# Loading each weight slab of the tail in two halves, one through SyncE's queue and one through ScalarE's

## The chip, the cores and the metric

The kernel runs on the eight cores of one Trainium2 chip, all of them with the same program. Each core has its own 64 tokens of the 512 to finish; no core waits for another. The time is the device time of the slowest core in microseconds (us). Each core is given its own copy of the inputs.

## The reference

The reference is one decoder layer in float32. The input is normalised and multiplied by a wide input matrix; half of the result goes through a recurrent mixing (RWKV-7), half through an attention with a forget gate (FoX). What follows is the tail, which the change touches:

```python
y = jnp.concatenate([y_rwkv, y_fox], axis=-1)
h = h + y @ w_out[i]
hn = rmsnorm(h, ffn_norm_g[i])
h = h + (jax.nn.silu(hn @ w_gate[i]) * (hn @ w_up[i])) @ w_down[i]
e = rmsnorm(p[i] @ ple_proj[i], ple_norm_g[i])
gate = jax.nn.sigmoid(rmsnorm(h, ple_gate_norm_g[i]) @ ple_gate_w[i] + ple_gate_b[i])
h = h + gate * e
```

The model width is 2048, the inner width of the feed-forward part 5632, and all weights are float32.

## The kernel before, in words

Each core first computes the mixing part for all tokens that its own 64 need (input projection, recurrence, attention), with weights in slabs `w_mix` that are loaded in halves of 512 KB. That part lasts to about 660 us. The tail then multiplies the core's 64 tokens by five weight matrices: `w_out`, `ple_proj`, `w_gate` and `w_up` by turns with `w_down`, and `ple_gate`. Those weights come as 166 slabs of 128 partitions by 2048 float32 (1 MB; a row of 8 KB for each partition, and a slab is one contiguous piece of memory). The list `SLABS` gives their order, and n is a slab's number in it.

A slab goes through four steps, each on its own engine.

- SyncE (SP in the trace) loads it into one of nine buffers (`RING`; eight are called `raw_ring`, the one of every ninth slab is called `raw`). The load of slab n waits on `lo_ready` until slab n-9 has been cut, since it takes that slab's buffer (`load_tail_slab`, line 1433).
- ScalarE (ACT) waits for the load on `slab_landed` and rounds the slab to a shorter float into `w_hi`, `w_hi_more` or `last_hi` (`round_tail_slab`, line 1439, the ACTIVATE of line 1450). This calls for `weights_used` of slab n-4, as there are four places for rounded slabs (`CUT_RING`).
- VectorE (DVE) subtracts the rounded from the loaded slab into `w_lo`, `w_lo_more` or `last_lo` (line 1454); the slab is then cut, and `lo_ready` counts it.
- TensorE (PE) multiplies the tokens by both parts (lines 1470 and 1471) and counts `weights_used`.

ScalarE and VectorE walk the slabs in order of n (`for n in range(N_SLABS + 1)`) and do the other steps of the tail at set places between them: they copy product sums from PSUM, apply SiLU and sigmoid, and twice, behind slabs 17 and 149, turn the sums into the new `h` and its normalised form (`act_residual`, `dve_residual`). Nothing is planned at run time: each engine's order is the order of the code, and the semaphores do the rest. SyncE's queue holds nothing but these loads from slab 9 on, and then the three stores of the output.

The semaphore count `landed_count(n)` is the number that a buffer's landing semaphore must reach for slab n: 16 for each load into that buffer so far, and 16 more for five buffers whose semaphore also served the loads of x.

Of the kernel before, what the change touches and what calls it, by code (L numbers as in the profile page):

```python
# [46 lines left out]
SLAB = 4 * WIDE  # L47
RING = 9
# [61 lines left out]
X_LOADS = range(0, 2), range(2, 4), range(4, 8), range(8, 12), range(12, KT)  # L110
# [35 lines left out]
N_SLABS = len(SLABS)  # L146
# [10 lines left out]
def layer(nc, d):  # L157
# [13 lines left out]
    def S(name):  # L171
        if name not in sems:
            sems[name] = nc.alloc_semaphore(name)
        return sems[name]
# [189 lines left out]
    hi_ready, lo_ready, weights_used = S("hi_ready"), S("lo_ready"), S("weights_used")  # L364
# [1039 lines left out]


    slab_landed = [S(f"input_landed_{i}") for i in range(RING)]
    landed_count = lambda n: 16 * (n // RING + 1) + (16 if n % RING < len(X_LOADS) else 0)
    cut_count = lambda n: 2 * IN_SLABS + n + 1
    flat = lambda t: t[:].rearrange("p s c -> p (s c)")
    def cut_slot(n, first, more, last):  # L1410
# [7 lines left out]
    raw_slot = lambda n: raw_ring[:, GIVEN_UP[n % RING - 1], :] if n % RING else flat(raw)  # L1418

    def slab_source(n):  # L1420
        kind, *where = SLABS[n]
        if kind == "out":
            return d["w_out"][where[0]]
        if kind == "ple":
            return d["ple_proj"][where[0]]
        if kind == "down":
            return d["w_down"][FF_KT * where[0] + where[1]]
        if kind == "ffn":
            return d[("w_gate", "w_up")[where[1]]][where[0], where[2]]
        return d["ple_gate"][2 * where[0] + where[1], where[2]]  # L1430


    def load_tail_slab(sp, n):
        if n >= RING:

            sp.wait_ge(lo_ready, cut_count(n - RING))
        sp.dma_start(raw_slot(n), slab_source(n)).then_inc(slab_landed[n % RING], 16)

    def round_tail_slab(act, n):
        act.wait_ge(slab_landed[n % RING], landed_count(n))  # L1440
        if n == 0:

            act.wait_ge(weights_used, 2 * (IN_SLABS - 2))
        if n == CUT_RING - 1:

            act.wait_ge(S("own_ready"), len(Y_PARTS))
        if n >= CUT_RING:

            act.wait_ge(weights_used, cut_count(n - CUT_RING))
        nc.scalar.activation(hi_slot(n), raw_slot(n), ACT.Copy).then_inc(hi_ready, 1)  # L1450

    def subtract_tail_slab(dve, n):
        dve.wait_ge(hi_ready, cut_count(n))
        nc.vector.tensor_tensor(lo_slot(n), raw_slot(n), hi_slot(n).bitcast(F32), ALU.subtract  # L1454
                                ).then_inc(lo_ready, 1)
# [131 lines left out]
    def act_residual(act, w, slab):  # L1587
        act.wait_ge(weights_used, cut_count(slab))
        for c in (1, 3):
            nc.scalar.activation(sums_stage[:, c, :], psum[c][:], ACT.Copy).then_inc(S("sums_staged_act"), 1)  # L1590
        round_tail_slab(act, slab + 2)
        for k in range(QUARTERS):
            act.wait_ge(S("hn_scaled"), QUARTERS * w + k + 1)
            nc.scalar.activation(hn_hl[:, quarter(k), 0, :], scaled_t[:, quarter(k), :], ACT.Copy
                                 ).then_inc(S("hn_hi_ready"), 1)
            if k == 1:
                round_tail_slab(act, slab + 3)
        nc.scalar.activation(square_t[:], h_t[:], ACT.Square).then_inc(S("h_squared"), 1)
# [207 lines left out]
    with nc.Block() as block:  # L1806

        @block.sync
        def _(sp):
# [100 lines left out]

            sp.wait_ge(lo_ready, 2 * IN_SLABS)
            load_tail_slab(sp, 0)

            for half in range(2):
                sp.wait_ge(S("input_quarter_used"), half + 1)
                for n in (4 * half + 1, 4 * half + 2):
                    load_tail_slab(sp, n)
                sp.wait_ge(weights_used, 2 * IN_SLABS - 1 + half)
                for n in (4 * half + 3, 4 * half + 4):
                    load_tail_slab(sp, n)  # L1920
# [66 lines left out]
        def _(act):  # L1987
# [29 lines left out]
            def group(g, gp):  # L2017
                for s in range(GROUP_SLABS):
                    for kt in range(KT):
                        if g == 0 and (s, kt) == FORGET_LOG_AT:  # L2020
                            act_forget(act)
                        if s < 6:
                            if gp is not None:
                                act_attention(act, s, kt, gp)
                                act_finish(act, s, kt, gp)
                            act_bonus(act, s, kt, g)
                            act_rwkv_prep(act, s, kt, g)
                        else:
                            act_bonus(act, s, kt, g)
                            act_recurrence(act, s, kt, g)  # L2030
                            act_fox_prep(act, s, kt, g)
                        if kt in round_at(s) and slab_of(g, s) + 2 < IN_SLABS:
                            round_slab(act, slab_of(g, s) + 2, halves=(round_at(s).index(kt),))
                        if g == last and (s, kt) == ACT_FIRST_CUT_AT:
                            round_tail_slab(act, 0)
# [270 lines left out]
```

## Time and profile before

| | us |
|---|---|
| median of 3 runs (1186.5 to 1187.51) | 1186.54 |
| the profiled execution's own time | 1193.08 |
| its span on the slowest core (core 1) | 1191.3 |
| spans of the eight cores | 1178.7 to 1191.3 |
| TensorE's busy time on core 1 | 1047.9 |
| VectorE's | 797.2 |
| ScalarE's | 620.9 |
| data moved by DMA on core 1 | 245.24 MB, mean 206 GB/s |

The span runs from the first to the last instruction of a core; 1.8 us of the execution's own time lie around it. The page cuts the span into 40 equal slices of about 30 us, and its rows for DMA read

```profile
DMA  8433542234422244222351899999999999999994
GB/s 248 137 124 102 124 143 79 72 90 107 134 73 62 88 137 121 88 58 94 93 148 55 276 329 344 340 337 347 337 336 345 339 338 342 342 334 344 339 336 153
```

A digit is the mean busy share of the core's 16 DMA engines in tenths, and 9 is 90% or more; the row beneath is what they moved. From slice 23 on, which is the tail, the digits are 9 and the rate stays between 329 and 347 GB/s.

### The profile page before, as it was taken

The page shows a single profiled execution, that of the slowest core. Times are in us where ns is not written, and L with a number is a line of the kernel's source. Part 1 is how long each engine was busy: PE and PEld are TensorE (multiplying, and loading weights), DVE is VectorE, ACT ScalarE, POOL GpSimd, SP SyncE. Part 2 cuts the span into 40 slices and gives each one's busy share as a digit, 9 for nine tenths or more (in the row PEclk, how much of TensorE's full clock was granted, in tenths as well). Part 3 has the DMA queues.
Part 4 walks back from the last instruction along what each step waited for, and adds up shares of the span by engine and source line. Part 5 has one row for each costly group of instructions (what it writes and reads, how often), then busy time and mean ns, then how long its engine had stood idle before and what let it go on. Part 6 is the DMA issues. An engine that isn't in the chain of part 4 may idle for free.

```text
span 1191.3 us, 19612 instructions; the slowest of 8 cores (1178.7 to 1191.3 us)
## 1 busy us (share of the span) xinstructions
PE 1047.9 (88%) x8242; PEld 781.5 (66%) x8242; DVE 797.2 (67%) x1076; ACT 620.9 (52%) x714; POOL 63.6 (5%) x137
## 2 busy tenths in 40 slices
PE   4999999999899999999999999997767767777787
PEld 3867766778667787667877677765544545445475
DVE  4678643567434675346754399898778777777777
ACT  5554233532335433343423485876666666666675
POOL 0101001101011110110100100000000000000000
PEclk8899899999899999998999998999999999999989
DMA  8433542234422244222351899999999999999994
GB/s 248 137 124 102 124 143 79 72 90 107 134 73 62 88 137 121 88 58 94 93 148 55 276 329 344 340 337 347 337 336 345 339 338 342 342 334 344 339 336 153
DMA packets 71393, 245.24 MB, mean 206 GB/s; under 512 B 31589, under 2 KB 33509, under 8 KB 49541
## 3 DMA queue, kind: packets, MB, share of 16 engines
q1 hardware_dynamic: 58506, 243.20, 62.7%
q10 hardware_dynamic: 12800, 0.79, 0.7%
q8 instruction: 65, 1.06, 0.4%
q14 instruction: 22, 0.18, 0.1%
HBM read 240.75 MB, written 3.21 MB: 205 GB/s over the span
## 4 chain that ended last, share of the span: by engine, by line
DMA 33%; PE 32%; DVE 22%; ACT 7%; issue 3%; ACTq 1%; SPq 1%; POOL 0%; DVEq 0%
DMA raw_ring<-w_up 10%; PE bank L405 7%; PE bank L402 7%; PE bank L454 6%; DMA raw_ring<-w_down 6%; DMA raw_ring<-w_gate 6%; PE bank L406 5%; DVE w_lo L1454 5%; DMA raw<-w_mix 3%; DVE last_lo L1454 2%; DVE w_lo_more L1454 2%; DMA raw_ring<-ple_gate 2%; DVE w_lo L397 2%; ACT w_hi L1450 2%; DMA block_t<-keys_scratch 1%
## 5 line engine op out<-in xcount | busy, mean ns | idle before, releaser
L402 PE MATMUL bank<-in_hl,w_hi 128*128 128x512 f32 x544 | 243.7, 448 | 31.3 <-DVE in_hl L2068 15.5
L405 PE MATMUL bank<-in_hl,w_hi 128*128 128x512 f32 x544 | 232.2, 427 | 0.0
L406 PE MATMUL bank<-in_hl,w_lo 128*128 128x512 f32 x544 | 219.3, 403 | 0.0
L1454 DVE TENSOR_TENSOR w_lo<-raw_ring,w_hi 128x2048 fp32r<-128x2048 f32 x73 | 167.1, 2289 | 32.5 <-ACT w_hi L1450 32.4
L1450 ACT ACTIVATE w_hi<-raw_ring 128x2048 fp32r<-128x2048 f32 x73 | 139.4, 1910 | 52.4 <-DMA raw_ring<-w_down 19.0
L402 PEld LDWEIGHTS bank<-in_hl,w_hi 128*128 128x128 f32 x544 | 105.4, 194 | 82.8 <-issue 13.5
L405 PEld LDWEIGHTS bank<-in_hl,w_hi 128*128 128x128 f32 x544 | 105.5, 194 | 30.7 <-issue 7.0
L1470 PE MATMUL bank<-w_hi,hn_hl 128*128 128x512 f32 x208 | 89.4, 430 | 35.6 <-DVE w_lo L1454 35.2
L406 PEld LDWEIGHTS bank<-in_hl,w_lo 128*128 128x128 f32 x544 | 105.2, 193 | 20.1
L391 ACT ACTIVATE w_hi<-raw 128x1024 fp32r<-128x1024 f32 x70 | 73.5, 1052 | 79.3 <-DMA raw<-w_mix 77.7
L397 DVE TENSOR_TENSOR w_lo<-raw,w_hi 128x1024 fp32r<-128x1024 f32 x70 | 92.4, 1327 | 29.4 <-ACT w_hi L391 28.9
L1454 DVE TENSOR_TENSOR w_lo_more<-raw_ring,w_hi_more 128x2048 fp32r<-128x2048 f32 x37 | 84.7, 2290 | 22.9 <-ACT w_hi_more L1450 22.9
L1454 DVE TENSOR_TENSOR last_lo<-raw_ring,last_hi 128x2048 fp32r<-128x2048 f32 x37 | 84.7, 2289 | 19.1 <-ACT last_hi L1450 19.1
L1450 ACT ACTIVATE last_hi<-raw_ring 128x2048 fp32r<-128x2048 f32 x37 | 70.7, 1910 | 28.7 <-DMA raw_ring<-w_down 13.0
L1471 PE MATMUL bank<-w_lo,hn_hl 128*128 128x512 f32 x208 | 84.3, 405 | 0.0
L1450 ACT ACTIVATE w_hi_more<-raw_ring 128x2048 fp32r<-128x2048 f32 x37 | 70.7, 1910 | 22.8 <-DMA raw_ring<-w_gate 7.4
L1470 PEld LDWEIGHTS bank<-w_hi,hn_hl 128*128 128x128 f32 x208 | 40.5, 195 | 62.0 <-DVE w_lo L1454 54.5
L397 DVE TENSOR_TENSOR w_lo_more<-raw,w_hi_more 128x1024 fp32r<-128x1024 f32 x34 | 41.0, 1219 | 37.7 <-ACT w_hi_more L391 37.7
L1470 PE MATMUL bank<-last_hi,hn_hl 128*128 128x512 f32 x104 | 44.3, 426 | 19.7 <-DVE last_lo L1454 19.5
L410 PE MATMUL bank<-in_hl,w_hi_more 128*128 128x132 f32 (+1 forms) x272 | 61.6, 303 | 0.0
L411 PE MATMUL bank<-in_hl,w_lo_more 128*128 128x66 f32 (+1 forms) x272 | 61.3, 244 | 0.0
L1470 PE MATMUL bank<-w_hi_more,hn_hl 128*128 128x512 f32 x104 | 44.1, 424 | 16.8 <-DVE w_lo_more L1454 16.5
(278 smaller groups left out, 1875.7 us busy)
## 6 DMA issues: line engine op xcount, KB each, us to landing
raw<-w_mix SPq DMA_DIRECT2D x104, 512.0 KB, 4.3
raw_ring<-w_down SPq DMA_DIRECT2D x40, 1024.0 KB, 23.5
raw_ring<-w_gate SPq DMA_DIRECT2D x39, 1024.0 KB, 23.4
raw_ring<-w_up SPq DMA_DIRECT2D x38, 1024.0 KB, 23.3
raw_ring<-w_out SPq DMA_DIRECT2D x15, 1024.0 KB, 9.1
raw_ring<-ple_gate SPq DMA_DIRECT2D x14, 1024.0 KB, 23.8
raw<-w_up SPq DMA_DIRECT2D x6, 1024.0 KB, 23.1
raw<-w_gate SPq DMA_DIRECT2D x5, 1024.0 KB, 24.0
```

What stands on the lines that cost most here:

```text
L391: nc.scalar.activation(hi_half(n, half), raw[:, half, :], ACT.Copy).then_inc(hi_ready, 1)
L397: nc.vector.tensor_tensor(lo_half(n, half), raw[:, half, :], hi_half(n, half).bitcast(F32), ALU.subtract).then_inc(lo_ready, 1)
L402: nc.tensor.matmul(out, w_h, x_hi, start=start, stop=False, skip_group_check=True)
L405: nc.tensor.matmul(out, w_h, x_lo, start=False, stop=False, skip_group_check=True)
L406: return nc.tensor.matmul(out, w_l, x_hi, start=False, stop=stop, skip_group_check=True)
L410: nc.tensor.matmul(out[:, 0:2 * width], w_h, x, start=start, stop=False, skip_group_check=True)
L411: return nc.tensor.matmul(out[:, 0:width], w_l, x[:, 0, :], start=False, stop=stop, skip_group_check=True)
L454: ins = nc.tensor.matmul(out[hp(h + cross)], weights[hp(h)], moving[hp(h)], start=start, stop=stop, skip_group_check=True)
L1450: nc.scalar.activation(hi_slot(n), raw_slot(n), ACT.Copy).then_inc(hi_ready, 1)
L1454: nc.vector.tensor_tensor(lo_slot(n), raw_slot(n), hi_slot(n).bitcast(F32), ALU.subtract).then_inc(lo_ready, 1)
L1470: nc.tensor.matmul(bank[:], both_parts(x), hi_slot(n)[:, cols], start=start, stop=False, skip_group_check=True)
L1471: return nc.tensor.matmul(bank[:], both_parts(x), lo_slot(n)[:, cols], start=False, stop=stop, skip_group_check=True)
```

## The change

From slab 12 on (`SHARED_FROM`) SyncE loads only the first 1024 columns of a slab, and ScalarE issues the load of the other 1024 columns. ScalarE does so right behind the rounding of slab n for slab n+7 (`LOAD_AHEAD`), which takes the buffer of slab n-2, and first waits on `lo_ready` until that one is cut. A half is 128 rows of 4 KB, which lie 8 KB apart in memory. Both halves count on the same landing semaphore, so that `landed_count` grows by 16 more for each shared load. 154 of the 166 slabs are loaded in this way.

```diff
     slab_landed = [S(f"input_landed_{i}") for i in range(RING)]
-    landed_count = lambda n: 16 * (n // RING + 1) + (16 if n % RING < len(X_LOADS) else 0)
+    SHARED_FROM = RING + 3
+    shared_before = lambda n: len(range(SHARED_FROM + (n - SHARED_FROM) % RING, n + 1, RING))
+    landed_count = lambda n: 16 * (n // RING + 1 + shared_before(n)) + (16 if n % RING < len(X_LOADS) else 0)
...
             sp.wait_ge(lo_ready, cut_count(n - RING))
-        sp.dma_start(raw_slot(n), slab_source(n)).then_inc(slab_landed[n % RING], 16)
+        if n < SHARED_FROM:
+            sp.dma_start(raw_slot(n), slab_source(n)).then_inc(slab_landed[n % RING], 16)
+        else:
+            sp.dma_start(raw_slot(n)[:, 0:SLAB // 2], slab_source(n)[:, 0:SLAB // 2]).then_inc(slab_landed[n % RING], 16)
+
+    LOAD_AHEAD = RING - 2
+    def load_second_half(act, n):
+        act.wait_ge(lo_ready, cut_count(n - RING))
+        act.dma_start(raw_slot(n)[:, SLAB // 2:SLAB], slab_source(n)[:, SLAB // 2:SLAB]
+                      ).then_inc(slab_landed[n % RING], 16)
...
         nc.scalar.activation(hi_slot(n), raw_slot(n), ACT.Copy).then_inc(hi_ready, 1)
+        if SHARED_FROM <= n + LOAD_AHEAD < N_SLABS:
+            load_second_half(act, n + LOAD_AHEAD)
```

On ScalarE, in the middle of the feed-forward part, the order before is this (a row gives the line, the operation, the tile written and the one read, the shape, and the semaphores it waits for):

```order
L1450 ACTIVATE last_hi<-raw_ring 128x2048 [waits weights_used,input_landed_5]
L1450 ACTIVATE w_hi<-raw_ring 128x2048 [waits weights_used,input_landed_6]
L1734 ACTIVATE pair_stage<-bank,rstd_h 128x512 [waits norm_ready,turned,weights_used]
L1450 ACTIVATE w_hi_more<-raw_ring 128x2048 [waits weights_used,input_landed_7]
L1654 ACTIVATE silu_t<-bank 128x256 [waits turned]
```

The same place on ScalarE in the changed kernel, where `input_landed_5` is the landing semaphore of the buffer of slabs 5, 14, 23 and so on:

```order
L1461 ACTIVATE last_hi<-raw_ring 128x2048 [waits weights_used,input_landed_5]
L1447 DMA raw_ring<-w_up 128x1024 [waits lo_ready]
L1461 ACTIVATE w_hi<-raw_ring 128x2048 [waits weights_used,input_landed_6]
L1447 DMA raw_ring<-w_up 128x1024 [waits lo_ready]
L1747 ACTIVATE pair_stage<-bank,rstd_h 128x512 [waits norm_ready,turned,weights_used]
L1461 ACTIVATE w_hi_more<-raw_ring 128x2048 [waits weights_used,input_landed_7]
L1447 DMA raw_ring<-w_up 128x1024 [waits lo_ready]
L1667 ACTIVATE silu_t<-bank 128x256 [waits turned]
```

Behind each rounding now stands one DMA of half a slab with a wait for a cut; everything else keeps its order. SyncE's queue at the last loads of the feed-forward part and the first of `ple_gate`, before:

```order
L1437 DMA raw<-w_down 128x2048 [waits lo_ready]
L1437 DMA raw_ring<-w_down 128x2048 [waits lo_ready] x5
L1437 DMA raw_ring<-ple_gate 128x2048 [waits lo_ready] x3
L1437 DMA raw<-ple_gate 128x2048 [waits lo_ready]
L1437 DMA raw_ring<-ple_gate 128x2048 [waits lo_ready] x8
```

and there in the changed kernel:

```order
L1442 DMA raw<-w_down 128x1024 [waits lo_ready]
L1442 DMA raw_ring<-w_down 128x1024 [waits lo_ready] x5
L1442 DMA raw_ring<-ple_gate 128x1024 [waits lo_ready] x3
L1442 DMA raw<-ple_gate 128x1024 [waits lo_ready]
L1442 DMA raw_ring<-ple_gate 128x1024 [waits lo_ready] x8
```

SyncE's loads keep their order and their waits, and only their width is halved.

## Rows read from the trace of the kernel before

**Rows 1.** The chain that ended last, whole span: shares by engine.
```profile
DMA 33%; PE 32%; DVE 22%; ACT 7%; issue 3%; ACTq 1%; SPq 1%; POOL 0%; DVEq 0%
```

**Rows 2.** Busy time by stretch, core 1: from:to length, PE PEld DVE ACT POOL, PEclk, DMA, GB/s.
```profile
662.00:800.00 138.00, 127.69 (x757) 95.86 (x755) 114.68 (x99) 100.92 (x94) 3.24 (x10) 0.93 1.00 335
800.00:1130.00 330.00, 242.87 (x1008) 170.43 (x1008) 257.08 (x136) 214.34 (x134) 0.00 (x0) 1.00 1.00 340
1130.00:1168.00 38.00, 32.82 (x184) 25.30 (x183) 31.93 (x28) 27.78 (x22) 0.00 (x0) 0.87 1.00 337
```

**Rows 3.** The chain in order of time from 800 us: start, length, what.
```profile
800.03 2.21 DVE w_lo L1454
802.26 20.73 DMA raw_ring<-w_gate
...
906.91 1.92 ACT w_hi L1450
908.86 2.30 DVE w_lo L1454
911.18 23.62 DMA raw_ring<-w_gate
...
1132.78 2.29 DVE w_lo L1454
```

**Rows 4.** DMA from 800 to 1100 us: core 0, then core 4.
```profile
DMA packets 14002, 102.07 MB, mean 340 GB/s; under 512 B 1551, under 2 KB 1551, under 8 KB 1551
DMA packets 13988, 101.91 MB, mean 340 GB/s; under 512 B 1555, under 2 KB 1555, under 8 KB 1555
```

**Rows 5.** Busy time 1165 to 1170 us: core 4, then core 5.
```profile
1165.00:1170.00 5.00, 4.93 (x30) 4.03 (x29) 5.00 (x3) 3.92 (x3) 0.00 (x0) 1.00 1.01 419
1165.00:1170.00 5.00, 3.04 (x13) 1.86 (x11) 5.00 (x4) 2.81 (x2) 0.00 (x0) 1.00 0.15 57
```

**Rows 6.** From 19 to 21 us: cores 1 and 6, and core 6's packets.
```profile
19.00:21.00 2.00, 1.76 (x6) 1.01 (x6) 1.85 (x4) 2.00 (x4) 0.00 (x0) 0.88 0.83 328
19.00:21.00 2.00, 2.00 (x6) 1.33 (x5) 1.85 (x3) 2.00 (x5) 0.00 (x0) 0.50 0.88 360
DMA packets 149, 0.72 MB, mean 360 GB/s; under 512 B 20, under 2 KB 20, under 8 KB 102
```

**Rows 7.** From 6 to 9 us: cores 4 and 7, and core 4's packets.
```profile
6.00:9.00 3.00, 0.00 (x0) 0.00 (x0) 1.30 (x2) 2.06 (x3) 0.00 (x0) 1.00 1.04 287
6.00:9.00 3.00, 0.00 (x0) 0.00 (x0) 0.89 (x1) 1.06 (x1) 0.00 (x0) 1.00 0.99 321
DMA packets 236, 0.86 MB, mean 287 GB/s; under 512 B 27, under 2 KB 27, under 8 KB 235
```

**Rows 8.** Core 1's timeline near 912 us, ScalarE: start, length, instruction, idle before.
```profile
912.98 1.91 ACT L1450 ACTIVATE w_hi<-raw_ring 128x2048 fp32r<-128x2048 f32 x1 [0.96 <-DMA raw_ring<-w_up]
```

**Rows 9.** Timeline near 593 us: ScalarE and its queue (ACTq).
```profile
592.81 1.06 ACT L391 ACTIVATE w_hi<-raw 128x1024 fp32r<-128x1024 f32 x1 [8.22 <-DMA raw<-w_mix]
592.82 2.36 ACTq L198 DMA_DIRECT2D keys_scratch<-M_t  x4
```

**Rows 10.** Timeline near 694 us: ScalarE, then VectorE.
```profile
693.13 1.90 ACT L1450 ACTIVATE w_hi_more<-raw_ring 128x2048 fp32r<-128x2048 f32 x1
694.93 1.90 ACT L1450 ACTIVATE w_hi<-raw_ring 128x2048 fp32r<-128x2048 f32 x1
693.92 2.28 DVE L1454 TENSOR_TENSOR w_lo<-raw_ring,w_hi 128x2048 fp32r<-128x2048 f32 x1
696.12 2.28 DVE L1454 TENSOR_TENSOR w_lo_more<-raw_ring,w_hi_more 128x2048 fp32r<-128x2048 f32 x1
```

**Rows 11.** Time to landing: loads of raw_ring 800 to 1100, and of w_out from 662.
```profile
DMA to landing us min/median/max: 19.4/23.6/25.3
raw_ring<-w_out SPq DMA_DIRECT2D x13, 1024.0 KB, 9.5
```

**Rows 12.** The page's DMA queues, ScalarE's: packets, MB, share of 16 engines.
```profile
q10 hardware_dynamic: 12800, 0.79, 0.7%
```

## The prediction

> **What bounds the kernel now.** I read the chain that ended last first. Over the whole span it is shared between DMA, TensorE and VectorE [rows 1], which says little, since the kernel has two parts. The same chain in order of time tells more: from 802 us on it goes load, rounding, subtraction, load, and so on [rows 3]. One round of it is 23.6 us of a load, 1.9 of ScalarE and 2.3 of VectorE, 27.9 us with the gaps, and it moves the ring on by nine slabs: 3.10 us a slab, or 9 x 1.0486 MB / 27.9 us = 338 GB/s. Before 802 and again behind 1133 us the chain runs through VectorE's subtractions, where computing catches up with slabs that have already landed.
>
> The busy times by stretch say why the load is so long [rows 2]. From 662 us the DMA engines are full, and from 800 to 1130 us they move 340 GB/s while VectorE is busy 257 of 330 us and ScalarE 214. So the loads are late, not the computing. From 800 to 1100 us the eight cores moved between 101.91 and 102.07 MB [rows 4]: one rate for all. That rate is not what a core's engines can do: between 1165 and 1170 us core 4 moves 419 GB/s with the same 8 KB rows, while core 5 is nearly done at 57 [rows 5]. I read it as a limit that two neighbouring cores share, about 680 GB/s for both. Nor is 23.6 us the time a load takes; it is a queue. When few loads were under way, those of w_out landed in 9.5 us [rows 11].
>
> **The change part by part.** *SyncE's queue.* The 154 loads there keep order and waits and lose half their bytes. SyncE sits waiting for cuts, so the cost is 0.
>
> *ScalarE's queue.* It gets 154 issues. Four such issues took 2.36 us, 0.59 each, and ran beside an ACTIVATE that had begun 0.01 us before them [rows 9]. A rounding takes 1.91 us, so an issue fits beside it. Cost 0; the cover is ScalarE's idle third [rows 2]. Where ScalarE rounds without a pause, its pitch is 1.80 us against VectorE's 2.20 [rows 10], so VectorE sets the pace. Were the issue not beside but behind the rounding, the pitch would be 2.39, 0.19 over VectorE's, and two such runs of about eight slabs would cost 16 x 0.19 = 3 us.
>
> *The wait for the cut of slab n-2.* Behind it on ScalarE stands the rounding of slab n+1, and VectorE waits for that. In the stretch that counts, slab n-2 is cut before slab n has landed: the slab rounded at 906.91 is cut at 911.16 and the one two later is rounded from 912.98 on [rows 3, 8]. Where ScalarE runs ahead of VectorE it does wait, but VectorE then has two rounded slabs (4.4 us) before it runs dry. Cost 0.
>
> *The later issue of the second half.* SyncE would have issued the whole load at 911.18, ScalarE issues its half at 913.0, 1.8 us later. Were the flight of 23.6 us a fixed latency, a round would last 1.8 us longer, and 330 / 27.9 = 11.8 rounds would cost 21 us. At the other end it costs 0, since a load issued later only stands in a shorter queue. I take 0: the 9.5 us of rows 11, at a full DMA, are nearer to a queue than to a latency.
>
> *More small packets.* Each load ends with one packet of under 512 B on each engine, and 154 loads more are 154 more for each engine. The nearest price is ScalarE's queue before: 12800 packets of 62 B took 0.7% of 16 x 1191.3 us, which is 10 ns each [rows 12], so 1.6 us an engine. It lies inside the room between 340 and 419 GB/s. Cost 0.
>
> *The rate of 4 KB pieces from two queues.* This is the term that decides, and no stretch of the trace shows it as it will be. The nearest is 19 to 21 us. There all cores load `w_mix` in halves of a slab, 4 KB pieces 8 KB apart, on the heels of x in 8 KB rows; on core 6, 82 of 129 large packets are of 4 KB [rows 6]. The eight cores moved 344, 328, 338, 340, 346, 348, 360 and 352 GB/s, mean 344.5, although the engines were busy for 83 to 96% of the time only. So in the same pattern two neighbours moved more than 680, with room left. The upper bound is the best core, 360. The lower bound is 6 to 9 us, where nearly all rows are of 4 KB and the engines full: the eight cores moved 287 to 321, mean 304 [rows 7]. But that comes out of the start, and x lies there in pieces 32 KB apart, so I take the nearer row, 344.5. A window of 2 us scatters by some 10 GB/s even in the mean of eight cores, so the sign is not certain.
>
> Where does a faster stream count? From 800 to 1130 us in full: 330 x (1 - 340/344.5) = 4.3 us. From 662 to 800 us the chain runs through VectorE, and slabs that land sooner wait; the 138 us would give 1.8 at most and 0 at least, and I take 0.9. Behind 1133 us computing sets the end again: 0.
>
> The Trainium skill speaks against this term. In "DMA: Bandwidth & Descriptors", section "Rules for kernel authors", it says that spreading loads over several issuing engines does not bring bandwidth, as all run on the same 16 DMA engines. The trace agrees so far as the 340 GB/s are not the issuing engine's limit [rows 4, 5]. By that rule alone the sum would be 0, the first rival. The same page, section "iDMA fabric — 4 AXI ports for 8 engines, asymmetric across TPBs", gives about 702 GB/s for two cores that share memory and both load in 4 KB rows from one queue. That would be 351 for a core, an estimate of 330 x (1 - 340/351) = 10 us saved; rows 2 show 340 with 8 KB rows.
>
> *Sum.* -4.3 - 0.9 = -5.2 us. The profiled execution took 1193.1 us (span 1191.3, 1.8 around it) and would take 1187.9. The runs without a profile have a median of 1186.5, 6.6 less; the same gain from there gives 1181.3 us. What a measurement of this kernel can tell from no change is about 0.2%, or 2.4 us.
>
> **The rivals.** *The limit does not care (no change).* If the two neighbours' 680 GB/s are all that the memory gives to any such stream, the rate stays, and the time is 1186.5, give or take 2. For it speaks how equal the eight cores are [rows 4]; against it rows 6, and 419 + 57 = 476 for the pair in rows 5 says nothing of a higher total.
>
> *The memory gives less to 4 KB pieces (slower).* Two queues have each engine alternate between two slabs, and each slab's memory is visited twice, once for the left and once for the right half. Place: everything from 662 to 1168 us, 506 us, since a slower stream soon binds where computing now does. At the full price of rows 7 it is 506 x (340/304 - 1) = +60 us, or 1246. As those rows come from a start in which all is slow, I take a fifth, +12, or 1198.5. It decides as soon as the rate falls below 340 by more than 1.6 GB/s (506 x 1.6/340 = 2.4 us). For it: rows 7. Against it: rows 6, with the pattern of this very change.
>
> *ScalarE is held up.* The 3 us above, or a dry queue behind slab 17, where ScalarE's two halves come some us late: 1187 to 1192.
>
> **How the numbers follow.** The forecast, a slightly faster stream, gets 0.41, with a range of its own of 1174 to 1184. No change gets 0.29, less to memory 0.25, ScalarE held up 0.05, of which 0.02 would be within the 0.2%. Faster is 0.41, the same 0.29 + 0.02 = 0.31, slower 0.25 + 0.03 = 0.28. The range of 8 in 10 goes from 1173 (the fast end of rows 6, 468 x (1 - 340/360) = 26 us, is counted to its half) to 1198, which leaves out the heavier half of the slow rival.
>
> **What would show it.** In the changed profile ScalarE's queue should have gained 80.7 MB and SyncE's lost as much. From 800 to 1130 us, or where it then ends, the rate should be 344 rather than 340 at a full DMA; 340 makes the first rival right, less the second. ScalarE's halves should land sooner than SyncE's 23 us, if its queue is the shorter, and landing times of above 25 us with DMA engines less than full would mean that the later issue counts after all. ScalarE's roundings should still be released by loads, and not by its own queue or by VectorE. The chain should still end in VectorE's subtractions behind slab 149. The forecast is wrong if the rate does not move, or if 4 KB pieces cost bandwidth.

## The result and the profile after

The changed kernel takes 1229.7 us (median of 4 runs, 1216.54 to 1246.36) against 1187.03 us before (4 runs). The ratio is 1.0293, with a 95% interval of 1.0248 to 1.0337: slower, and beyond the end of the forecast range. The profiled execution took 1224.7 us, its span 1222.9 on core 0.

Some runs are lengthened by a disturbance that hits either kernel; the ratios leave these out, the medians do not.

Two things grew. The mean of the eight spans went from 1184.3 to 1202.6 us, so every core is later. And the slowest core now stands 20.3 us above that mean, where it stood 7.0 above it.

The page of the changed kernel, in 40 slices of 30.6 us (busy tenths of the DMA engines, what they moved) and by queue (packets, MB, share of 16 engines):

```profile
DMA  8443522234422344222343999999999999999992
GB/s 240 137 134 108 159 78 78 73 101 98 138 77 70 104 96 126 83 77 86 105 113 134 329 327 327 335 329 330 314 311 323 331 336 313 322 322 322 335 328 75
...
q1 hardware_dynamic: 58506, 162.46, 44.0%
q10 hardware_dynamic: 34976, 81.54, 19.0%
...
DMA 43%; PE 29%; DVE 17%; ACT 6%; issue 3%; ACTq 1%; SPq 1%; POOL 0%; DVEq 0%; POOLq 0%
```

The change does what it says: ScalarE's queue (q10) carries 81.54 MB where it carried 0.79 [rows 12], and the engines are as full in the tail as before. They only move less: 311 to 336 GB/s instead of 329 to 347. DMA's share of the chain went from 33 to 43% [rows 1].

Busy times by stretch, core 0 and then its neighbour core 1 from 800 us (columns as in rows 2):

```profile
662.00:800.00 138.00, 127.43 (x796) 97.15 (x796) 109.72 (x96) 95.76 (x94) 3.23 (x10) 0.90 0.98 326
800.00:1130.00 330.00, 239.55 (x922) 169.17 (x921) 237.22 (x124) 198.32 (x124) 0.00 (x0) 0.94 0.99 323
...
800.00:1130.00 330.00, 240.10 (x987) 168.84 (x986) 252.11 (x132) 212.62 (x132) 0.00 (x0) 0.99 1.00 341
```

And the DMA packets from 800 to 1100 us, core 0 and core 1:

```profile
DMA packets 26597, 96.95 MB, mean 323 GB/s; under 512 B 2956, under 2 KB 2956, under 8 KB 26585
DMA packets 27977, 101.99 MB, mean 340 GB/s; under 512 B 3106, under 2 KB 3106, under 8 KB 27965
```

The two neighbours together moved 663 GB/s, where two cores at the rate of rows 4 moved 680. Before, all eight cores had the same rate; now core 1 still has 340 and core 0 has 323. The other three pairs moved 664 each.

Loads by tile and queue on core 0 in the same stretch (count, KB each, median us from issue to landing), and the chain in order of time:

```profile
raw_ring<-w_gate SPq DMA_DIRECT2D x29, 512.0 KB, 8.8
...
raw_ring<-w_gate ACTq DMA_DIRECT2D x28, 512.0 KB, 23.0
```

```profile
786.89 24.59 DMA raw_ring<-w_up
811.51 24.12 DMA raw_ring<-w_gate
835.66 23.77 DMA raw_ring<-w_up
...
1142.41 20.93 DMA raw_ring<-ple_gate
1163.36 1.93 ACT w_hi L1461
1165.31 2.29 DVE w_lo L1467
```

On this core the left halves (SyncE) are there 9 us after their issue and the right ones (ScalarE) after 23, and a slab can be rounded only when both are. ScalarE also issues later, so that from 800 to 1100 us a right half lands 16.3 us (median) behind the left half of the same slab; on the other cores it is 2.5 to 15.4 us. Load follows load with hardly a pause until 1163 us. From there to the end it is computing, as before: 1222.9 - 1165.31 = 57.6 us here, and 1191.3 - 1132.78 = 58.5 from the same kind of row before [rows 3]. So the whole loss arises in the stream of loads.

How much of it do the rows explain on core 0, against core 1 before, whose subtraction stood at 1132.78, 32.5 us sooner? The lower rate gives 330 x (340/323 - 1) = 17 us from 800 us on and 138 x (335/326 - 1) = 4 ahead of it. Left halves that land 16.3 us ahead are, at 3.25 us a slab, five halves, or 2.6 MB, that are in the ring and of no use yet, and loading them takes 8 us at 323 GB/s. This 8 is an estimate from these figures. Some 3 us are left; this core's first load of the tail was also issued 3.1 us later than core 1's (661.08 against 657.96 us).

### The profile page after: what moved, and what is told of

Its sections match the earlier page's. It is cut to its first block, busy times and chain, and to the rows that moved or that the text cites. A ratio compares the mean times of both kernels' runs of the same rounds, so it can differ in the third digit from the quotient of the medians.

```text
span 1222.9 us, 19766 instructions; the slowest of 8 cores (1188.6 to 1222.9 us)
## 1 busy us (share of the span) xinstructions
PE 1064.7 (87%) x8242; PEld 795.8 (65%) x8242; DVE 797.2 (65%) x1076; ACT 620.6 (51%) x714; POOL 63.6 (5%) x137
## 3 DMA queue, kind: packets, MB, share of 16 engines
q10 hardware_dynamic: 34976, 81.54, 19.0%
## 4 chain that ended last, share of the span: by engine, by line
DMA 43%; PE 29%; DVE 17%; ACT 6%; issue 3%; ACTq 1%; SPq 1%; POOL 0%; DVEq 0%; POOLq 0%
DMA raw_ring<-w_gate 10%; DMA raw_ring<-w_up 9%; DMA raw_ring<-w_down 8%; PE bank L405 6%; PE bank L454 6%; PE bank L402 5%; PE bank L406 4%; DMA raw<-w_mix 4%; DVE w_lo L397 2%; DMA raw<-w_gate 2%; DVE w_lo L1467 2%; DMA cf<-solved_scratch 2%; DMA raw_ring<-ple_gate 2%; DMA block_t<-keys_scratch 2%; ACT w_hi L391 1%
## 5 line engine op out<-in xcount | busy, mean ns | idle before, releaser
L1483 PE MATMUL bank<-w_hi_more,hn_hl 128*128 128x512 f32 x104 | 47.1, 453 | 28.3 <-DVE w_lo_more L1467 28.1
```

The costliest lines, as they stand in the source:

```text
L1483: nc.tensor.matmul(bank[:], both_parts(x), hi_slot(n)[:, cols], start=start, stop=False, skip_group_check=True)
```

## The experiments

Three theories at first. **P**: pieces of 4 KB lower the rate. **Q**: two queues that take turns on the DMA engines lower it. **L**: the second half is issued late, or the halves of a slab drift apart. The runs were made on four other chips. Where before ran beside them it took 1193 to 1198 us, and each ratio is to the runs of before on the same chip.

### Queues, loads and lateness

*One queue.* Both column halves by SyncE, in two loads:

```diff
             sp.dma_start(raw_slot(n)[:, 0:SLAB // 2], ...)
+            sp.dma_start(raw_slot(n)[:, SLAB // 2:SLAB], ...)
...
-        if SHARED_FROM <= n + LOAD_AHEAD < N_SLABS:
-            load_second_half(act, n + LOAD_AHEAD)
```

> From slab 12 on both column halves are issued by SyncE, one right behind the other; ScalarE issues none. 4 KB rows, two loads a slab, one queue. Theory P (pieces of 4 KB lower what two neighbouring cores get from memory together, from 680 to 664 GB/s): about 332 GB/s on every core from 800 to 1100 us, spans up by 12 to 14 us on all cores alike, time 1198 to 1201. Theory Q (two queues on each DMA engine, which alternates between two slabs): 340 GB/s as before, 1186 to 1189. Theory L (the second half is issued some us late, so that fewer bytes are under way and neighbours share unequally): 340 GB/s, 1186 to 1189.

Measured: 1213.71 us, 1.0165 [1.0123, 1.0208], 324 to 331 GB/s from 800 to 1100 us. Without any second queue more than half of the loss is still there. SyncE's queue on the slowest core (start, length):

```profile
899.50 3.40 SPq L1442 DMA_DIRECT2D raw_ring<-w_gate  x1
902.93 1.57 SPq L1443 DMA_DIRECT2D raw_ring<-w_gate  x1
904.55 1.05 SPq L1442 DMA_DIRECT2D raw_ring<-w_gate  x1
```

An issue that takes 0.33 us in the changed kernel mostly takes 1.0 to 3.4 here, one behind the other: SyncE is held up in issuing. That no time can be seen to go there is shown with packed halves further down.

*Whole slabs by turns.* Even slabs by SyncE, odd ones by ScalarE, each in one load with rows of 8 KB:

```diff
-        else:
-            sp.dma_start(raw_slot(n)[:, 0:SLAB // 2], ...)
+        elif n % 2 == 0:
+            sp.dma_start(raw_slot(n), slab_source(n)) ...
...
-        act.dma_start(raw_slot(n)[:, SLAB // 2:SLAB], ...)
+        act.dma_start(raw_slot(n), slab_source(n)) ...
```

> From slab 12 on whole slabs in rows of 8 KB, the even ones through SyncE's queue and the odd ones through ScalarE's (issued where the changed kernel issues its second halves). Two queues, one load a slab. Theory P: 340 GB/s on every core, 1186 to 1190. Theory Q: about 664 GB/s for two neighbours, 1199 at best, and up to 1245 where the two share unequally. Theory L: a pair keeps 680 GB/s, but its cores differ by 10 to 20 GB/s, 1195 to 1215.

Measured: 1198.97 us, 1.0002 [0.9976, 1.0028]. The second queue alone costs nothing and gives nothing, and Q falls.

*Halves by partitions.* The same two queues, but 64 partitions each (`raw_slot(n)[0:P // 2]` and `[P // 2:P]`), with rows of 8 KB:

> As the changed kernel, but a slab is halved by partitions (0 to 63 by SyncE, 64 to 127 by ScalarE) and not by columns: rows stay 8 KB, two queues, two loads a slab at the same places in the program. Theory P: 680 GB/s for two neighbours and 340 each, 1186 to 1190. Theory Q: 664 GB/s for two neighbours, 1199 to 1245. Theory L: 680 for two neighbours but unequal, 1195 to 1215.

Measured: 1297.68 us, 1.0817 [1.0741, 1.0893], which no theory had foreseen. Packets from 800 to 1100 us, core 0:

```profile
DMA packets 12611, 82.68 MB, mean 276 GB/s; under 512 B 2525, under 2 KB 2525, under 8 KB 2525
```

This is a loss of its own, and is taken up again below.

*Issued at the same time, and still later.* `LOAD_AHEAD = RING - 1` lets ScalarE issue its half when SyncE issues the other one; `RING - 3` lets it issue one rounding later than the change does:

> As the changed kernel, but ScalarE issues the second half of slab n+8 behind the rounding of slab n (LOAD_AHEAD 8 for 7), where it waits about 1 us for the cut of slab n-1 and so issues at the same time as SyncE. 4 KB rows, two queues. Theory P: 332 GB/s on every core, equal, 1198 to 1201. Theory Q: 664 for two neighbours and unequal as in the changed kernel, 1215 to 1245. Theory L: both halves land after the same 23 us, 340 GB/s each, 1186 to 1190.

> As the changed kernel, but ScalarE issues the second half of slab n+6 behind slab n (LOAD_AHEAD 6 for 7), 3 us later still. P alone: ratio 1.016, as the total of two neighbours does not care. L: the two halves' landing times lie further apart, neighbours differ more than with LOAD_AHEAD 7, and the ratio is 1.035 to 1.06.

Measured: 1218.12 us, 1.0170 [1.0116, 1.0224], and 1230.54 us, 1.0256 [1.0222, 1.0290]. With the earlier issue all cores move 327 to 330 GB/s, but the halves do not land together: over the cores the medians are 11 to 20 us on the left and 25 on the right, from issues at the same time. So the drift does not come from the late issue. With the later issue they are 14 to 17 and 19 to 21; ScalarE's issue is then 5 to 6 us behind SyncE's, so that a right half lands 9 to 11 us behind its left one, within the range of the change, and so is the time.

*The changed kernel and the kernel before once more,* unchanged:

> The changed kernel itself once more, so that it stands on one chip beside the others of this group (ScalarE's half is issued for slab n+7, about 2 us behind SyncE's). If its time is set by 4 KB pieces alone (P), it takes as much as the kernel with both halves in SyncE's queue took against the kernel before: a ratio of 1.016, equal spans in each pair of neighbours. If the late issue adds to it (L), the ratio is 1.025 to 1.035, the mean span of the eight cores is up by 17 us as there, and the slowest core is 15 to 35 us above that mean.

> The kernel before itself once more, with its profile on the same chip as the others of this group. Ratio 1.00; all eight cores equal within 1 GB/s between 800 and 1100 us, at 336 to 340 GB/s (the first chip gave 340). This is the rate from which the loss of the others is counted.

Measured: 1226.71 us, 1.0226 [1.0159, 1.0293], and 1196.22 us for before in the run with the profile. The changed kernel moved 318 to 334 GB/s in that profile, its pairs 652 to 657; before moved 337 to 339 on every core. So the loss is not one of a certain chip.

### The length of a piece

Here the weights are packed so that the left halves of a slab follow one another in memory, then the right ones. The pieces stay 4 KB and nothing lies between them:

```diff
+    halves = lambda w: w.reshape(*w.shape[:-1], 2, SLAB // 2).swapaxes(-3, -2)
...
+                sp.dma_start(raw_slot(n)[:, h * (SLAB // 2):(h + 1) * (SLAB // 2)], slab_source(n)[h]) ...
```

That is the version with two loads, both by SyncE; in the other one load takes both halves.

> Both halves in SyncE's queue, and the weights laid out in memory so that each half slab is contiguous (128 rows of 4 KB without gaps); slabs 0 to 11 are loaded whole from the same layout. Two loads a slab, one queue. If the loss with 4 KB pieces comes from the gaps of 4 KB between them in memory, this takes as long as the kernel before (ratio 1.00). If it comes from the length of the pieces or from the number of loads, ratio 1.016.

> The same layout with contiguous halves, but one load for the whole slab, whose pieces are still of 4 KB (a partition's row comes from two places): pieces of 4 KB, one load and one set of closing small packets a slab, one queue. If the length of the pieces costs, ratio 1.016 and about 2.2% less rate than the kernel before. If the doubled loads with their small packets cost, ratio 1.00.

Measured: 1.0108 [1.0074, 1.0142] with two loads, from two runs, and 1206.83 us, 1.0093 [1.0076, 1.0110] with one. One queue, one load for each slab, the same bytes in the same places of the buffers: the pieces are shorter and a row comes from two places 512 KB apart, and 0.9% is lost. With two loads the pieces of each load follow one another, and the loss is no smaller, so the length is what both share. Two loads bring twice the small packets (3000 to 3015 a core instead of about 1507) and hold SyncE up just as in the first experiment, 13.12 us for eight issues (904.13 to 917.25 us on core 2), and the intervals of the two still overlap.

*By turns with 4 KB pieces, 2 KB pieces, and 16 KB rows:* the packed load of whole slabs in two queues by turns; the packing and the load with four quarters (`h=4`) in SyncE's queue; and slabs packed in pairs, 2 MB a load with rows of 16 KB, for which the ring becomes four pairs.

> Whole slabs through SyncE's and ScalarE's queue by turns, as before with no loss, but from the layout with contiguous halves, so that all pieces are of 4 KB; one load a slab. If the two queues do harm only where the two halves of one slab travel in different queues (L), this costs what pieces of 4 KB cost in one queue: ratio 1.009, cores equal. If two queues with 4 KB pieces are by themselves worse than one (Q), ratio 1.02 and about 654 GB/s for two neighbours.

> The kernel before with the weights laid out in quarters: all slabs in one load by SyncE, in pieces of 2 KB. If every piece has a fixed cost (P), going from 8 to 4 KB cost 2 to 3% of the rate with one piece more a row, and two pieces more cost twice that again: 310 to 320 GB/s, ratio 1.03 to 1.04. If 4 KB was special, less than 1.015.

> The other way: from slab 18 on two consecutive slabs are packed side by side in memory and loaded in one load of 2 MB in rows of 16 KB, into eight buffers (the ninth is used to slab 9 only). If every piece has a fixed cost (P), half of what 8 to 4 KB cost comes back: 341 to 345 GB/s where the kernel before has 336 to 340, ratio 0.994 to 0.997. If pieces above 8 KB gain nothing, 1.00, or up to 1.01 where the coarser ring lets the DMA run dry behind slab 17.

Measured: 1210.64 us, 1.0108 [1.0070, 1.0147]; 1235.02 us, 1.0310 [1.0267, 1.0352]; 1209.07 us, 1.0071 [1.0032, 1.0110]. Packets from 800 to 1100 us on core 0, each from its own kernel: 2 KB pieces, 4 KB in one load, 8 KB (before, on another chip than rows 4), 16 KB.

```profile
DMA packets 47607, 94.67 MB, mean 316 GB/s; under 512 B 1445, under 2 KB 1445, under 8 KB 47596
```

```profile
DMA packets 25685, 99.14 MB, mean 330 GB/s; under 512 B 1508, under 2 KB 1508, under 8 KB 25674
```

```profile
DMA packets 13948, 101.64 MB, mean 339 GB/s; under 512 B 1550, under 2 KB 1550, under 8 KB 1550
```

```profile
DMA packets 6991, 101.79 MB, mean 339 GB/s; under 512 B 777, under 2 KB 777, under 8 KB 777
```

The means of the eight cores are 316, 330, 338 and 340 GB/s. P holds: the loss grows as the pieces get shorter. And the sizes fit: 506 us of stream times (338/330 - 1) is 12.3 us, and 0.93% of 1196 is 11.1; for 2 KB it is 35 us, and 3.1% is 37. One engine's time for a piece (its length over a sixteenth of the rate) is 104, 199, 388 and 771 ns: about 9 ns on top of 47.5 ns for each KB. This is a fit to four rates under the limit that two neighbours share, and no measurement of one engine by itself; it says why 16 KB rows bring so little more. What they brought was lost in the ring of four pairs, ahead of the stream (stretch as in rows 2, core 0):

```profile
662.00:800.00 138.00, 124.19 (x818) 92.18 (x817) 107.07 (x96) 93.45 (x96) 4.01 (x13) 0.95 0.94 312
800.00:1100.00 300.00, 230.36 (x898) 163.10 (x896) 228.29 (x121) 189.71 (x121) 0.00 (x0) 0.94 1.00 339
```

From 662 to 800 us the engines are full for 94% of the time only and move 312 GB/s, where before moved 331 to 336 on that chip; 138 x (333/312 - 1) is 9.3 us, and 0.71% of 1197 is 8.5.

### The second half of the loss

4 KB pieces explain 0.9 to 1.1 of 2.3 to 2.9%. They also explain what a pair of cores moved in the first profile, 663 to 664 GB/s, but neither that one of the two got less than the other nor that halves land apart. For the rest the theory was now **C**: two halves of one slab in two queues get out of step. Its rival **G** was the gap of 4 KB between the pieces of a half, which packing takes away. Four more runs: the changed kernel with packed halves (`slab_source(n)[0]` by SyncE, `[1]` by ScalarE); the halves as in the change, but both halves of a slab by the same engine, in turns; the halves by partitions, both by SyncE; and the changed kernel on the same chip.

> The changed kernel, but each half of a slab lies in one piece of memory, so that its 4 KB pieces follow one another. SyncE still loads the left halves and ScalarE the right ones. Coupling theory (C: two halves of one slab in two queues get out of step, and what is lost beyond the piece length is lost by that): as the changed kernel, ratio 1.020 to 1.030, left halves landing in 8 to 18 us and right ones in 22 to 25, neighbouring cores' spans apart by up to 20 us. Memory-gap theory (G: with two queues, a memory area visited twice, 4 KB pieces 8 KB apart, costs the rest): ratio 1.009 to 1.012 as for the packed halves in one queue, 329 to 331 GB/s on all cores.

> Each slab's two column halves (4 KB pieces 8 KB apart, two loads of 512 KB) are issued by one and the same engine, SyncE for even slabs and ScalarE for odd ones. The halves, the gaps and the number of loads are those of the changed kernel, the queues are two, and no slab is split between them. C: ratio 1.009 to 1.014, 329 to 331 GB/s on all cores, like whole slabs in turns with 4 KB pieces (1.0108). G, or a price for the number of loads: 1.02 or more, as the changed kernel. If the rest of the one-queue kernel's loss (1.0165 against 1.0093) was the blocked issue on SyncE, it is gone here, since each queue holds at most nine loads.

> Each slab is loaded by SyncE alone in two loads of 64 partitions each, in rows of 8 KB. If the loss of the partition halves in two queues (1.0817, 276 to 297 GB/s) came from a load of 64 partitions as such, 1.06 to 1.09 again at 280 to 300 GB/s. If it came from splitting a slab between two queues (C in another dress), 1.000 to 1.007 at 335 to 340 GB/s.

> The changed kernel on the same chip as the three others, the measure for them: ratio 1.020 to 1.030, neighbouring cores unequal, slowest core over 10 us above the mean of the eight.

Measured: packed halves in two queues 1211.6 us, 1.0111 [1.0082, 1.0140]; gapped halves by turns 1.0307 [1.0261, 1.0353], from two runs; the changed kernel 1228.75 us, 1.0247 [1.0213, 1.0281]. C falls at both ends. With slabs split between queues but packed, the second per cent is gone; with no slab split but the gaps kept, it is all there, though in another form: the pairs move only 638 to 651 GB/s, and the slowest core stands no more than 7 us above the mean of the eight. The two halves of a slab land 12 to 18 us apart there, although one queue holds both. Loads of the packed version on core 1, 800 to 1100 us:

```profile
raw_ring<-w_gate SPq DMA_DIRECT2D x29, 512.0 KB, 19.8
raw_ring<-w_gate ACTq DMA_DIRECT2D x29, 512.0 KB, 22.5
```

The halves keep in step now (20 to 22 against 22 to 23 us on all cores; a right half lands 2 to 5 us behind its left one), with issues as late as in the change. In one queue the halves of a slab landed 7 to 10 us apart with the gaps and 2 to 4 us apart when packed. So the drift comes from the layout, not from the split or from the late issue. The changed kernel beside it, cores 4 and 5:

```profile
DMA packets 28716, 104.68 MB, mean 349 GB/s; under 512 B 3191, under 2 KB 3191, under 8 KB 28703
DMA packets 25135, 91.59 MB, mean 305 GB/s; under 512 B 2799, under 2 KB 2799, under 8 KB 25125
```

Two neighbours at 349 and 305, with 654 between them, and core 5 ends 53 us after core 4 (1236.7 and 1183.5). Packed, all eight move 328 to 330. About half of the second loss lies on all cores: the mean of the eight spans is 1200.2 us packed and 1210.2 in the change; the rest is that the slowest core stands 19 us above that mean where it stood 8 above it.

Partition halves in one queue are slower still: six runs took 1378 to 1448 us, a scatter that gives no ratio, and in the profiled one, of 1393 us, the slowest core moved 70.04 MB in the 300 us, 233 GB/s with the engines full. A load of 64 partitions is slow whoever issues it.

*Why gaps cost.* Three readings were left. **S**: with a pitch of 8 KB all pieces of a half begin at every second 4 KB of memory, so that a load uses only a part of what serves it. **R**: the same stretch is visited twice. **G**: any gap. One run lengthens each row in memory by 4 KB that nobody loads, which makes the pitch 12 KB; the other gives left and right halves areas of their own and keeps the pitch of 8 KB:

```diff
+        v = np.zeros((*w.shape[:-1], 3, SLAB // 2), np.float32)
+        v[..., :2, :] = w.reshape(*w.shape[:-1], 2, SLAB // 2)
```

```diff
+        v = np.zeros((*w.shape[:-2], 2, P, 2, SLAB // 2), np.float32)
+        v[..., 0, :] = w.reshape(*w.shape[:-1], 2, SLAB // 2).swapaxes(-3, -2)
```

> The changed kernel with each row of a slab lengthened in memory by 4 KB that nobody loads: left and right half still lie side by side, and the 4 KB pieces of a load are 12 KB apart instead of 8. Alignment theory (S: pieces 8 KB apart all begin on every second 4 KB of memory, so a load uses only a part of what serves it; 12 KB alternates): ratio 1.009 to 1.013 and 328 to 331 GB/s on all cores, as with halves in one piece (1.0111). Second-visit theory (R: the same stretch of memory is visited for the left and later for the right half): 1.020 to 1.030 with unequal cores, as the changed kernel (1.0247). Gap theory (G: any pieces that do not follow one another cost): 1.020 to 1.030 too.

> The changed kernel with the left and right halves in two areas of memory of their own, in each of which the 4 KB pieces are still 8 KB apart with 4 KB between them that nobody loads. S: 1.020 or more, since the pitch of 8 KB stays. R: 1.009 to 1.013 and 328 to 331 GB/s on all cores, since no stretch is visited twice. G: 1.020 to 1.030. So a 12 KB pitch alone at the packed time speaks for S, this one alone for R, neither for G, both would mean that the change needs the pitch and the second visit together.

Measured: 1207.24 us, 1.0121 [1.0096, 1.0147] with the pitch of 12 KB, and 1224.94 us, 1.0275 [1.0226, 1.0324] with areas of their own. Loads from 800 to 1100 us on core 0, first with 12 KB, then with the areas:

```profile
raw_ring<-w_gate SPq DMA_DIRECT2D x29, 512.0 KB, 20.7
raw_ring<-w_gate ACTq DMA_DIRECT2D x29, 512.0 KB, 22.2
```

```profile
raw_ring<-w_gate SPq DMA_DIRECT2D x29, 512.0 KB, 15.6
raw_ring<-w_gate ACTq DMA_DIRECT2D x29, 512.0 KB, 23.0
```

At 12 KB, with gaps (of 8 KB now) and a second visit, the halves are in step, every core moves 330 to 331 GB/s and the second per cent is gone. So neither a gap as such (G) nor the second visit as such (R) costs this; it takes the pitch of 8 KB. In areas of their own the time stays high and the halves drift apart again (a right half lands 8 to 14 us behind its left one, against 2 to 4 at 12 KB). That the pitch matters fits S; why it does, no run shows. And this run is not clean. From 800 to 1100 us it moves 328 to 331 GB/s on all cores, as at 12 KB, and a part of its loss came ahead of that, with the first slabs, which it loads whole from both areas (loads of 650 to 720 us, core 0, first 12 KB, then the areas):

```profile
raw_ring<-w_out SPq DMA_DIRECT2D x9, 1024.0 KB, 8.3
```

```profile
raw_ring<-w_out SPq DMA_DIRECT2D x9, 1024.0 KB, 15.0
```

From 662 to 720 us its cores move 288 to 319 GB/s, against 320 to 334 at 12 KB. Behind that, from the rounding of slab 12 to that of slab 149, it takes 441 us (mean of the eight cores) against 431, so some 10 of the 16 us between the two mean spans lie in the stream of halves. Neighbours share equally in this profile, so the pitch alone did not part them. Unequal sharing was seen only where the pitch and the second visit come together, and not in every such run (327 to 330 with the earlier issue); how it arises remains open. With one queue the pitch seems to cost less (1.0165 against 1.0108 packed, both with two loads), but those intervals overlap. No version beat the kernel before.

## Why the prediction was wrong

**What bounds the kernel** was read rightly. It is a rate that two neighbours share, and all of the loss arose in the stretches named for it; behind them computing takes the same 58 us as before.

**SyncE's and ScalarE's queue, cost 0.** Right as to the issues. ScalarE on core 0, and its queue:

```profile
899.91 1.92 ACT L1461 ACTIVATE w_hi<-raw_ring 128x2048 fp32r<-128x2048 f32 x1 [1.94 <-DMA raw_ring<-w_up]
899.92 0.33 ACTq L1447 DMA_DIRECT2D raw_ring<-w_gate  x1
903.70 1.92 ACT L1461 ACTIVATE w_hi_more<-raw_ring 128x2048 fp32r<-128x2048 f32 x1 [1.87 <-DMA raw_ring<-w_up]
903.71 0.33 ACTq L1447 DMA_DIRECT2D raw_ring<-w_gate  x1
```

As in rows 9 the issue runs beside the rounding, and the rounding takes 1.92 us as in rows 8. The idle time before it ends with a load, not with a cut or an issue, so **the wait for the cut, cost 0**, held too.

**The later issue, cost 0.** The bounds were 0 and 21 us, and a small price is not excluded. One rounding earlier gave 1.0170, where the change gave 1.0247 on the same chip; one later gave 1.0256 against 1.0226 on another. The intervals overlap in both pairs. With packed halves the same late issue gives 1.0111, no more than one queue does. Nor did ScalarE's halves land sooner than SyncE's 23 us, as the prediction had it; SyncE's did.

**More small packets, cost 0.** Right within the intervals: twice as many of them leave the packed kernel where it was.

**The rate of 4 KB pieces from two queues, -5.2 us.** This step failed, in sign and size. It put 344.5 GB/s for 340; it became 332 on the mean of the eight cores, and 323 on the slowest. The row chosen was a window of 2 us in which, as the prediction itself noted, engines were idle for up to 17% of the time and a good part of the large packets were of 8 KB [rows 6]. It was also misread: of the eight rates listed, cores 0 and 1 sum to 672 and cores 2 and 3 to 678, so only two of the four pairs moved more than 680. The other row, with engines full and nearly all pieces 4 KB [rows 7], had the right sign, though its 304 was far too low, and it was called the lower bound. The prediction gave such windows a scatter of some 10 GB/s and then drew 4.5 GB/s out of one. Why the rate was that high from 19 to 21 us was not tried. In its place the runs showed two losses: 330 GB/s for packed 4 KB pieces where 8 KB pieces give 338, and the pitch of 8 KB, for which the sum had no term.

**The rival that came true** is the one of less memory rate for 4 KB pieces, with its place (506 us). For the piece length its price also came close: 12 us were named, and 11.1 measured with one load in one queue. That is luck, as the 12 was a fifth of 60 and no row gave the fifth. Its mechanism was not what the runs showed: alternating between two slabs costs nothing (1.0002), one queue loses as much to 4 KB pieces as two (1.0093 and 1.0108), and a second visit at a pitch of 12 KB adds nothing that can be told from packed halves (1.0121 and 1.0111). It was given 0.25 only. For where the pieces lie the prediction had no term, although it set rows 7 aside in part for pieces 32 KB apart. This second loss is worth 1.4% between packed halves and the change on the same chip, 16 us, more than the first. It also parts two neighbours, and the slowest core is what is timed.

The rule of the Trainium skill that the first rival drew on ("DMA: Bandwidth & Descriptors", "Rules for kernel authors") agrees with the run of whole slabs by turns, 1.0002: a second queue brings no bandwidth. The 702 GB/s that the same page of the Trainium skill gives for a pair with 4 KB rows ("iDMA fabric — 4 AXI ports for 8 engines, asymmetric across TPBs") was not reached in this kernel: 330 + 330 = 660 with packed 4 KB pieces, and 676 with 8 KB.

On the pitch, the Trainium skill ("DMA: Bandwidth & Descriptors", "Latency and other measured facts") says that rows of memory a large power of two apart slow DMA down, and that a few KB of padding cure it. Its measurements are for pitches of 512 KB and more. The runs here point the same way at 8 KB: the ratio is 1.0247 with that pitch, and 1.0121 with 4 KB of padding, on another chip. What in the memory does it, no trace of this case shows.

## What to carry to other kernels

Where two neighbours stream at once, first look at how long a contiguous piece is and how far apart the pieces of one load lie; a second queue brought nothing here (1.0002). Cutting a contiguous slab by columns made both worse at once, and a layout in memory that fits the cut (packed halves, or a row padded to a pitch of 12 KB) takes back about half of the loss, from 1.0247 to 1.0111. Take a rate from a stretch with full engines that lasts much longer than one load, not from a burst.

## What the runs showed of the hardware beside that

*The two halves cost unlike.* In the changed kernel, core 0, 800 to 1100 us, the same number of bytes took 54.4% of the engines' time from SyncE's queue and 44.7% from ScalarE's:

```profile
q1 hardware_dynamic: 13320, 48.50, 54.4%
q10 hardware_dynamic: 13265, 48.29, 44.7%
```

With the pitch of 12 KB it was 50.7 and 49.1, and with the halves in areas of their own, at the pitch of 8 KB, 47.9 and 51.5. So the difference needs the pitch and the second visit together. The left piece is read first and the right one beside it some microseconds later, and the second seems cheaper; the cause was not tried.

*64 partitions.* Loads to half of the partitions moved 276 to 297 GB/s with two queues and 233 to 298 with one, with full engines on every core, so that it is not the neighbours' common limit. The Trainium skill, "SBUF — State Buffer", "Door 1: The DMA port swizzle", has partitions 0 to 63 reach only half of the ports into the on-chip memory. The traces agree in direction only: with two queues the rates are 0.66 to 0.71 of the 419 GB/s of rows 5, and loads of both halves were under way together.

*Issuing can block.* With two loads of 512 KB for each slab in one queue, SyncE's issues mostly took 1.0 to 3.4 us each instead of 0.33, yet with packed halves it cost no time that could be measured (1.0108 against 1.0093 with one load, the intervals overlapping).
